# The residual added when the heads' slabs are kept, and half of the norm's sums made by VectorE

## The chip, the cores and the metric

The program runs on one core of a Trainium2 chip. The metric is the device time of one execution, in microseconds (us), taken as the median of several executions. The engines are named as the profile names them: PE is TensorE (matmuls), PEld its weight loads, DVE VectorE, ACT ScalarE, POOL GpSimd, SP SyncE, which here only issues DMAs.

## The reference

One layer of a hybrid decoder, for 272 prompt tokens (16 of them learned meta tokens) and 32 sample tokens (8 sequences of 4). All is float32. What matters here:

```
q, k, v, iq, ik, iw, p = split(x @ w_in)
a = sparse_attention(q, k, v, iq, ik, iw)             # 1024 channels
m = (pooled(p) @ w_pool) * pool_scale                 # 1024 channels
mix = concat([a, m]) @ w_out                          # 2048 channels, contraction over 2048
x1 = layer_norm(ALPHA * x + mix, ln1_g, ln1_b)        # ALPHA = 2 ** 0.25
f = w_down( silu(conv(x1 @ w_up)[gate]) * conv(x1 @ w_up)[val] )
y = layer_norm(ALPHA * x1 + f, ln2_g, ln2_b)
```

The keys and values of the sample tokens come from a paged cache. The norm needs the sum and the sum of squares of z = ALPHA * x + mix over the 2048 channels of each token.

## The kernel before

**Layout.** Channels lie on the 128 partitions, tokens along the free dimension. 2048 channels are 16 blocks of 128; NQ = 290 tokens are kept of 304. Each float32 operand of the large matmuls is split into a high part (ACT, `w_hi`) and the rest (DVE, `w_lo`, in `lo(n)`), and a product is three matmuls (`three`, L506 to L508).

**Chunks and slabs.** Weights stream in chunks of 512 KB (`raw`, a ring of 3, `load_chunk` on SP's queue). Chunk n of a slab gives four output blocks, one in each of four PSUM banks `G[:, 0..3]`. When a slab's last chunk has run, an engine moves the four banks away and counts each on `g_free`; the first matmul of the next slab into bank j waits for that count. Chunks are numbered through: 58 to 73 are the part of the output projection that contracts over m (four slabs, SL_M), 74 to 89 (AO to AO+15) the part that contracts over the heads a (four slabs, SL_A), and from 90 (UP0) on the up-projection.

**Attention around chunks 58 to 73.** Between these chunks PE does the attention: `TURN` lists the first five chunks and `FILL` the rest, each with the value units (1 MB of value cache each, 4 DMAs) applied after it. SP's queue loads the even units and the weight chunks in one fixed order, GpSimd's queue the odd units. `load_value_unit(u)` waits until an earlier unit has been used, so it holds up what stands behind it in SP's queue.

**The m slabs.** DVE copies the banks of slab SL_M + s to `z1` (`keep_m`, L1816), blocks 4s to 4s+3. The copies stand in DVE's order after `lo(f + 2)` of the slab's last chunk f (f = 61, 65, 69, 73).

**x times alpha.** `x_b`, the whole of x (four DMAs of 608 KB), is loaded at chunks 75, 77, 80 and 82 into the place of the split x. In the head slabs DVE does 16 times z = ALPHA * x + z (`add_x`, L2041), then subtracts a shift (block 0's mean over its partitions, `unshift` and `unshift_partial`), and at the end of each slab adds the banks to z (L2087).

**The norm's sums.** ACT squares the 16 blocks into `sq`. After chunk UP0, PE sums z (L957) and then the squares (L963) over partitions and blocks: 16 matmuls each, with 32 columns of ones as weights, four of them side by side in the four column groups of the array. ACT copies the first result out (`part_a`), DVE the second (`part_b`, L2096). After chunk UP0+1 PE spreads both over all partitions (`first_spread`, L971): it waits for part_a, then for part_b, and PE's queue is in order, so chunk UP0+2 waits behind. The up-projection itself runs on z scaled by ln1_g (`y_hi`, `y_lo`; `scaled_low`, L2017, makes y_lo on DVE), with the norm put in afterwards, so that PE need not wait for mean and variance. PE waits for y_lo two blocks at a time, and for `lo(n)` before each chunk n.

DVE's order behind the last head slab, which the prediction follows:

```
4 evictions (L2087) ; scaled_low(8..11) ; lo(UP0+2) ; scaled_low(12..15) ; lo(UP0+3)
wait part_mm >= 2 ; copy part_b ; lo(UP0+4)
```

Of the kernel before, what the change touches and what calls it, by code (L numbers as in the profile page):

```python
# [10 lines left out]
T = TP + TS  # L11
# [59 lines left out]
GATHERED = 11  # L71

# [37 lines left out]
def layer(nc, xT, w_iq, w_ik, w_in, w_out, w_up, w_down, kT_cache, v_cache, ik_cache, pages,  # L110
# [25 lines left out]
    x_b = put("x_b", [128, KB, T], f32, xr)  # L136
# [78 lines left out]
    sc = put("sc", [128, SEG])  # L215
# [5 lines left out]
    ik_d = put("ik_d", [128, T])  # L221
# [18 lines left out]
    with ExitStack() as ctx:  # L240
# [32 lines left out]
        s_masked, new_rep, x_added = sem("s_masked"), sem("new_rep"), sem("x_added")  # L273
# [120 lines left out]
        def _(sp):  # L394
# [41 lines left out]
            for i in range(32):  # L436
# [20 lines left out]
            for f, units in TURN:  # L457
                if f > 58:
                    load_chunk(f + RING)
                for u in units:  # L460
                    if u > 1 and u % 2 == 0:
                        load_value_unit(sp, SPE, u + 4)
            for i in range(3 * NH):
                f, units = FILL[i]
                if f is not None:
                    load_chunk(f + RING)
                for u in units:
                    if u + 4 < 32 and u % 2 == 0:
                        load_value_unit(sp, SPE, u + 4)
            for n in range(75, UP0 + RING):  # L470
                load_chunk(n)
                if n == 75:
                    sp.wait_ge(v_used, 32)
                    sp.wait_ge(on_done, 2)
                if n in (75, 77, 80, 82):
                    k = 4 * (75, 77, 80, 82).index(n)
                    sp.dma_start(x_b[:, k:k + 4, :].rearrange("p k t -> p (k t)"),
                                 xT[:, k * T:(k + 4) * T]).then_inc(x_in[4 + k // 4], 16)
# [24 lines left out]
        def _(pe):  # L503
# [448 lines left out]
            def first_sums():  # L952

                pe.wait_ge(g_free, 4 * SL_UP)
                for g in range(4):
                    for q in range(4):
                        mm = pe.matmul(A[32 * q:32 * q + 32, 1, 0:NQ], ones[:, 0:32], z1q[:, 4 * g + q, :],  # L957
                                       start=g == 0, stop=g == 3)
                mm.then_inc(part_mm, 1)
                pe.wait_ge(squared, KB)  # L960
                for g in range(4):
                    for q in range(4):
                        mm = pe.matmul(A[32 * q:32 * q + 32, 2, 0:NQ], ones[:, 0:32], sq[:, 4 * g + q, :],  # L963
                                       start=g == 0, stop=g == 3)
                mm.then_inc(part_mm, 1)
# [7 lines left out]
            def sums(z, tmp, slab, round_):  # L973

                n = z.shape[2]
                pe.wait_ge(z_gathered, GATHERED)
                pe.wait_ge(sq_gathered, GATHERED)
# [72 lines left out]
        def _(pool):  # L1050
# [38 lines left out]
            def gather(z, tmp):  # L1089

                for k in range(1, 12):
# [4 lines left out]
                    if k > 1:  # L1096
                        pool.wait_ge(z_gathered, k - 1)
                    pool.tensor_tensor(tmp[:, 1], z[:, 0] if k == 1 else tmp[:, 1], z[:, k], ALU.add).then_inc(z_gathered, 1)
                    pool.wait_ge(squared, KB + k + 1)
                    if k > 1:  # L1100
                        pool.wait_ge(sq_gathered, k - 1)
# [43 lines left out]
        def _(act):  # L1145
# [281 lines left out]
            def squares(g):  # L1427
                if g:
                    act.wait_ge(sq_gathered, 4 * g - 1)
# [21 lines left out]
            for f in range(AO, UP0):  # L1451
# [5 lines left out]
                if f == AO + 7:  # L1457
# [119 lines left out]
        def _(dve):  # L1577
# [232 lines left out]
            def keep_m(s, last):  # L1810
                for j in range(4):
# [4 lines left out]
                    dve.tensor_copy(z1[:, k, M0:T], G[:, j, 0:NQ]).then_inc(g_free, 1)  # L1816
# [216 lines left out]
            def unshift_partial(k):  # L2033
                dve.wait_ge(shift_kept, 1)
                dve.wait_ge(x_added, k + 1)
                dve.tensor_tensor(z1q[:, k], z1q[:, k], ln_a[:, 0], ALU.subtract).then_inc(prepared, 1)

            def add_x(k):
                dve.wait_ge(x_in[4 + k // 4], 32)
                dve.wait_ge(g_free, 4 * SL_A)  # L2040
                dve.scalar_tensor_tensor(out=z1q[:, k], in0=x_b[:, k, M0:T], scalar=ALPHA, in1=z1q[:, k],  # L2041
                                         op0=ALU.mult, op1=ALU.add).then_inc(x_added, 1)

            for f in range(AO, UP0):
                lo(f + 2)
                if f in (AO + 1, AO + 2):
                    for k in range(2 * (f - AO) - 2, 2 * (f - AO)):
                        add_x(k)
                if f == AO + 4:
                    for k in range(4, 8):  # L2050
                        add_x(k)
# [5 lines left out]
                if f == AO + 8:  # L2057
                    for k in range(8, 12):
                        add_x(k)
                if f == AO + 9:  # L2060
                    for k in range(8, 12):
                        unshift_partial(k)
                if f == AO + 10:
                    for k in range(12, 16):
                        add_x(k)
                if f == AO + 12:
                    for k in range(12, 16):
                        unshift_partial(k)
                if f == AO + 13:
                    dve.wait_ge(y_high, 1)  # L2070
                    dve.tensor_tensor(y_lo[:, :, NQ:NW].rearrange("p k c -> p c k"), ln1_sb[:],
                                      y_hi[:, :, NQ:NW].rearrange("p k c -> p c k").bitcast(f32),
                                      ALU.subtract).then_inc(y_low, 1)
                    for k in range(4):
                        scaled_low(k)
                if f == AO + 14:
                    for k in range(4, 8):
                        scaled_low(k)
                if f % 4 == 1:
                    s = (f - AO) // 4  # L2080
                    for j in range(4):
                        k = 4 * s + j
                        wait_tile(dve, SL_A + s, j, f)
                        dve.wait_ge(x_added, k + 1)
# [237 lines left out]
```

## Time and profile before

| | us |
|---|---|
| median of 3 runs | 1318.0 (1317.57 to 1318.89) |
| profiled execution, its time | 1318.8 |
| profiled execution, its span | 1317.1 |
| PE busy | 1294.1 (98%) |
| DVE busy | 788.5 (60%) |
| ACT busy | 600.9 (46%) |
| mean granted TensorE clock | 0.996 |

The span runs from the first to the last instruction in the trace; the execution's own time is 1.7 us longer. Busy times overlap, for the engines run side by side. Matmuls are pipelined: in a timeline each row's length holds the tail that the next matmul overlaps, so what a matmul costs is read from one start to the next.

### The profile page before, as it was taken

To read this page: it belongs to the slowest core of one execution; us is meant where nothing else is said; L and a number is where in the kernel's file an instruction comes from. 1 tells how busy PE (TensorE), PEld (TensorE's weight loads), DVE (VectorE), ACT (ScalarE), POOL (GpSimd) and SP (SyncE) were. 2 spreads that over 40 slices of the span, in tenths; PEclk is the share of its full clock that TensorE was granted. 3 is DMA by queue.
4 is the path that set the end of the run, shared out by engine and by line. 5 is a ranking of instruction groups with operands and counts; after the bars stand their busy time and mean duration, and the time that the engine had idled before them with its cause. 6 is when DMAs were issued, how large, how long until landed. Compare 5 with 4: busy or idle time off the path is not lost.

```text
span 1317.1 us, 25374 instructions
## 1 busy us (share of the span) xinstructions
PE 1294.1 (98%) x9676; PEld 1207.0 (92%) x9676; DVE 788.5 (60%) x1305; ACT 600.9 (46%) x981; POOL 189.5 (14%) x303
## 2 busy tenths in 40 slices
PE   9999999999999999999999999999999999999995
PEld 9988777776669999999999999999999999999995
DVE  5658877774437798765565566556556545443434
ACT  4443322343334566654554565455456333333434
POOL 4510000013210030110010001001000500120202
PEclk9999999999999999999999999999999999999998
DMA  8768999989977455565555555555555655555552
GB/s 273 240 205 305 309 375 364 274 286 363 362 279 254 141 158 163 158 172 166 166 156 175 163 158 173 165 166 154 175 164 156 201 162 162 171 162 163 165 169 72
DMA packets 99276, 271.50 MB, mean 206 GB/s; under 512 B 13161, under 2 KB 21682, under 8 KB 99026
## 3 DMA queue, kind: packets, MB, share of 16 engines
q1 hardware_dynamic: 83266, 221.86, 54.5%
q10 hardware_dynamic: 8464, 28.88, 6.5%
q0 software_dynamic: 7424, 19.15, 4.2%
q8 instruction: 76, 1.25, 0.4%
q14 instruction: 46, 0.38, 0.1%
HBM read 264.66 MB, written 5.18 MB: 205 GB/s over the span
## 4 chain that ended last, share of the span: by engine, by line
PE 91%; DMA 4%; DVE 2%; SPq 1%; issue 1%; ACT 1%; ACTq 0%; DVEq 0%
PE G L506 27%; PE G L507 27%; PE G L508 27%; PE A L865 2%; DMA k_ring<-in_kT_cache 2%; DMA raw<-in_w_iq 1%; PE A L680 1%; PE A L780 1%; SPq L332 1%; PE A L696 0%; DVE w_lo L1597 0%; DVE z L2013 0%; PE A L793 0%; SPq L311 0%; ACT w_hi L1162 0%
## 5 line engine op out<-in xcount | busy, mean ns | idle before, releaser
L1597 DVE TENSOR_TENSOR w_lo<-raw,w_hi 128x1024 fp32r<-128x1024 f32 (+1 forms) x352 | 433.9, 1233 | 385.4 <-ACT w_hi L1162 384.4
L1162 ACT ACTIVATE w_hi<-raw 128x1024 fp32r<-128x1024 f32 (+1 forms) x352 | 371.6, 1056 | 488.9 <-PE G L508 447.5
L506 PE MATMUL G<-x_hi,w_hi 128*128 128x290 f32 (+1 forms) x1664 | 499.9, 300 | 2.2 <-DVE w_lo L1597 1.1
L507 PE MATMUL G<-x_lo,w_hi 128*128 128x290 f32 (+1 forms) x1664 | 494.4, 297 | 0.0
L508 PE MATMUL G<-x_hi,w_lo 128*128 128x290 f32 (+1 forms) x1664 | 491.3, 295 | 0.0
L506 PEld LDWEIGHTS G<-x_hi,w_hi 128*128 128x128 f32 x1664 | 312.2, 188 | 10.7 <-issue 9.5
L507 PEld LDWEIGHTS G<-x_lo,w_hi 128*128 128x128 f32 x1664 | 313.9, 189 | 0.2
L508 PEld LDWEIGHTS G<-x_hi,w_lo 128*128 128x128 f32 x1664 | 312.0, 188 | 0.0
L506 PE MATMUL G<-h_hi,w_hi 128*128 128x288 f32 x704 | 208.6, 296 | 0.0
L507 PE MATMUL G<-h_lo,w_hi 128*128 128x288 f32 x704 | 207.7, 295 | 0.0
L508 PE MATMUL G<-h_hi,w_lo 128*128 128x288 f32 x704 | 207.0, 294 | 0.0
L508 PEld LDWEIGHTS G<-h_hi,w_lo 128*128 128x128 f32 x704 | 132.6, 188 | 0.0
L507 PEld LDWEIGHTS G<-h_lo,w_hi 128*128 128x128 f32 x704 | 132.1, 188 | 0.1
L506 PEld LDWEIGHTS G<-h_hi,w_hi 128*128 128x128 f32 x704 | 131.9, 187 | 0.1
L2126 DVE SCALAR_TENSOR_TENSOR conv<-u_ext,cp_sb,conv 128x304 f32<-128x304 f32 x176 | 90.2, 533 | 38.4 <-ACT conv L1517 35.3
L1133 POOL COPY c_state<-u_ext 128x36 f32<-128x36 f32 x44 | 13.3, 302 | 371.6 <-ACT u_ext L1503 328.9
L1110 POOL COPY u_ext<-c_state 128x32 f32<-128x32 f32 x44 | 36.4, 858 | 168.2 <-DVE conv L2126 123.2
L506 PE MATMUL G<-y_hi,w_hi 128*128 128x292 f32 x192 | 57.5, 299 | 0.4 <-DVE conv L2143 0.4
L507 PE MATMUL G<-y_lo,w_hi 128*128 128x292 f32 x192 | 56.9, 296 | 0.0
L508 PE MATMUL G<-y_hi,w_lo 128*128 128x292 f32 x192 | 56.8, 296 | 0.0
L1517 ACT ACTIVATE conv<-u_ext,cp_sb 128x304 f32<-128x304 f32 x88 | 51.4, 635 | 0.0
L506 PE MATMUL G<-m_hi,w_hi 128*128 128x290 f32 x128 | 40.3, 315 | 0.0
(347 smaller groups left out, 1364.6 us busy)
## 6 DMA issues: line engine op xcount, KB each, us to landing
raw<-in_w_up SPq DMA_DIRECT2D x176, 512.0 KB, 3.6
raw<-in_w_down SPq DMA_DIRECT2D x88, 512.0 KB, 3.6
k_ring<-in_kT_cache SPq DMA_DIRECT2D x128, 256.0 KB, 4.9
raw<-in_w_in ACTq DMA_DIRECT2D x48, 512.0 KB, 5.3
raw<-in_w_out SPq DMA_DIRECT2D x32, 512.0 KB, 6.7
v_ring_x<-in_v_cache SPq DMA_DIRECT2D x32, 256.0 KB, 5.5
v_ring_x<-in_v_cache POOLq DMA_DIRECT2D x28, 256.0 KB, 6.1
v_ring_p<-in_v_cache SPq DMA_DIRECT2D x20, 256.0 KB, 5.2
```

The costliest lines, as they stand in the source:

```text
L332: eng.dma_start(k_ring[:, UNIT * (u % 4) + i, :], kT_cache[bass.ds(r, 1)].rearrange("a p n -> p (a n)")).then_inc(k_in[u % 4], 16)
L506: pe.matmul(out, hi, xh, start=start, stop=False)
L507: pe.matmul(out, hi, xl, start=False, stop=False)
L508: return pe.matmul(out, lo, xh, start=False, stop=stop)
L680: mm = pe.matmul(A[32 * h:32 * h + 32, bank, :], q_pad[:, b, 2 * h:2 * h + 2, :], k_ring[:, slot:slot + UNIT, 128 * h:128 * h + 128], star ...
L865: mm = pe.matmul(A[32 * i:32 * i + 32, 2, :], p_tok[:, b // 4, b % 4, UNIT * u + i, :], value_slot(w, i), start=u == 0, stop=u == 3)
L1110: pool.tensor_copy(dst[:, :, :, 0:2], src).then_inc(ctx_put, 1)
L1133: pool.tensor_copy(dst, src[:, :, :, 0:2]).then_inc(tail_put, 1)
L1162: act.activation(w_hi[:, c, 0:width], raw[:, c, 0:width], ACT.Copy).then_inc(hi_done, 1)
L1517: act.activation(conv[:, j, 0:UO], u_ext[:, j, 0:UO], ACT.Identity, scale=cp_sb[:, t, 0:1], bias=cp_sb[:, t, 3:4]).then_inc(conv_a, 1)
L1597: dve.tensor_tensor(w_lo[:, c, 0:width], raw[:, c, 0:width], w_hi[:, c, 0:width].bitcast(f32), ALU.subtract).then_inc(lo_done, 1)
L2126: return dve.scalar_tensor_tensor(out=conv[:, j, 0:UO], in0=u_ext[:, j, w:w + UO], scalar=cp_sb[:, t, w:w + 1], in1=conv[:, j, 0:UO], op0= ...
```

## The change

The 16 additions `add_x` go. In their place `keep_m` does z = ALPHA * x + G instead of a copy, with x in four tiles `x_m` of 290 columns (148 KB each). They are loaded by 16 DMAs, four for each m slab, on SP's queue (`load_residual`), at the chunks 61, 63, 67 and 71. The first group waits for conditions under which the places of the tiles are free (`s_rsum` is the latest), the others until the slab before has been kept. DVE adds up the blocks 0 to 8 of z and of the squares (16 additions, `add_up`, most of them waiting for the one before), so `first_sums` has 8 matmuls for each sum instead of 16. The small y_hi and y_lo columns are made earlier, and the order of DVE's work in the head slabs and after them changes. The counts of the second norm's semaphores move by one, with no change in its work.

```diff
-    x_b = put("x_b", [128, KB, T], f32, xr)
+    x_m = [put(f"x_m{j}", [128, NQ], f32, o) for j, o in enumerate((sc_at, r7 + 704, r7 + 1888, ik_at))]
 # SP's queue
+            def load_residual(s):
+                if s:
+                    sp.wait_ge(g_free, 4 * (SL_M + s))
+                else:
+                    sp.wait_ge(s_rsum, 1)
+                    sp.wait_ge(rows_out, 16)
+                    sp.wait_ge(s_masked, 1)
+                for j in range(4):
+                    k = 4 * s + j
+                    sp.dma_start(x_m[j][:], xT[:, k * T + M0:k * T + T]).then_inc(x_in[4 + s], 16)
             for f, units in TURN:
                 if f > 58:
                     load_chunk(f + RING)
+                if f == 61:
+                    load_residual(0)
                 for u in units:
...
                 if f is not None:
                     load_chunk(f + RING)
+                if f in (63, 67, 71):
+                    load_residual((f - 59) // 4)
...
-                if n == 75:
-                    sp.wait_ge(v_used, 32)
-                    sp.wait_ge(on_done, 2)
-                if n in (75, 77, 80, 82):
-                    k = 4 * (75, 77, 80, 82).index(n)
-                    sp.dma_start(x_b[:, k:k + 4, :]..., xT[:, k * T:(k + 4) * T]).then_inc(x_in[4 + k // 4], 16)
 # TensorE
             def first_sums():
                 pe.wait_ge(g_free, 4 * SL_UP)
-                for g in range(4):
-                    for q in range(4):
-                        mm = pe.matmul(A[32 * q:32 * q + 32, 1, 0:NQ], ones[:, 0:32], z1q[:, 4 * g + q, :], ...)
-                mm.then_inc(part_mm, 1)
-                pe.wait_ge(squared, KB)
-                (the same for sq, into bank 2)
+                for acc, src, ready, squares_done, bank in ((1, z1q, z_gathered, 0, 1), (2, sq, sq_gathered, KB, 2)):
+                    pe.wait_ge(ready, 1)
+                    if squares_done:
+                        pe.wait_ge(squared, squares_done)
+                    for k in range(8, 16):
+                        q = 32 * (k % 4)
+                        mm = pe.matmul(A[q:q + 32, bank, 0:NQ], ones[:, 0:32], ln_a[:, acc] if k == 8 else src[:, k, :],
+                                       start=k < 12, stop=k >= 12)
+                    mm.then_inc(part_mm, 1)
 # VectorE, keep_m
-                    dve.tensor_copy(z1[:, k, M0:T], G[:, j, 0:NQ]).then_inc(g_free, 1)
+                    if j == 0:
+                        dve.wait_ge(x_in[4 + k // 4], 80)
+                    dve.scalar_tensor_tensor(out=z1[:, k, M0:T], in0=x_m[j][:], scalar=ALPHA, in1=G[:, j, 0:NQ],
+                                             op0=ALU.mult, op1=ALU.add).then_inc(g_free, 1)
 # VectorE, the head slabs
+            def add_up(src, acc, blocks, done):
+                for k in blocks:
+                    ins = dve.tensor_tensor(ln_a[:, acc], src[:, 0] if k == 1 else ln_a[:, acc], src[:, k], ALU.add)
+                    if k == FIRST_GATHERED:
+                        ins.then_inc(done, 1)
+                    else:
+                        then(ins)
   AO+1, 2, 4, 8, 10:  - add_x (16 in all)
   AO+4:   + the small y_lo columns (before at AO+13)
   AO+8, AO+10:  unshift_partial(8..11), (12..15) (before at AO+9, AO+12)
   AO+9:   + add_up(z1q, 1, range(1, 5), z_gathered)
   AO+12:  + add_up(z1q, 1, range(5, 9), z_gathered)
   AO+13:  + add_up(sq, 2, range(1, 5), sq_gathered)      - scaled_low(0..3)
   AO+14:  + scaled_low(0, 1), add_up(sq, 2, range(5, 7), sq_gathered)      - scaled_low(4..7)
             dve.wait_ge(g_free, 4 * SL_UP)
+            for k in range(2, 4):
+                scaled_low(k)
+            dve.wait_ge(squared, 9)
+            add_up(sq, 2, range(7, 9), sq_gathered)
+            for k in range(4, 8):
+                scaled_low(k)
+            lo(UP0 + 2)
             for k in range(8, 12):
                 scaled_low(k)
-            lo(UP0 + 2)
+            lo(UP0 + 3)
             for k in range(12, 16):
                 scaled_low(k)
-            lo(UP0 + 3)
             dve.wait_ge(part_mm, 2)
             dve.tensor_copy(ln_a[:, 4], A[:, 2, 0:NQ]).then_inc(part_b, 1)
```

## Rows read from the trace of the kernel before

**Rows 1.** The page: busy time of the engines, whole span.
```profile
PE 1294.1 (98%) x9676; PEld 1207.0 (92%) x9676; DVE 788.5 (60%) x1305; ACT 600.9 (46%) x981; POOL 189.5 (14%) x303
```

**Rows 2.** Waits of TensorE over the whole span, longest in total first.
```profile
PE A L680 <- DMA k_ring<-in_kT_cache: 1.6, 3, 0.9
...
PE A L560 <- POOL tiny L1053: 1.1, 1, 1.1
```

**Rows 3.** Timeline of TensorE, 444 to 456 us: start, length, engine, line, operation, releaser.
```profile
449.32 2.16 PE L957 MATMUL A<-z,ones 128*32 128x290 f32 x32
451.29 2.14 PE L963 MATMUL A<-sq,ones 128*32 128x290 f32 x32
453.36 0.40 PE L506 MATMUL G<-y_hi,w_hi 128*128 128x292 f32 x1
```

**Rows 4.** Timeline of TensorE, 455.8 to 476 us, the spread of the sums.
```profile
456.70 1.14 PE L971 MATMUL A<-ln_a,ones 128*128 128x290 f32 x4
457.46 0.51 PE L506 MATMUL G<-y_hi,w_hi 128*128 128x292 f32 x1
```

**Rows 5.** Timeline of VectorE, 425 to 470 us, around the norm.
```profile
442.51 1.81 DVE L2017 SCALAR_TENSOR_TENSOR y_lo<-z,ln_sb,y_hi 128x290 fp32r<-128x290 f32 x4
444.24 1.22 DVE L1597 TENSOR_TENSOR w_lo<-raw,w_hi 128x1024 fp32r<-128x1024 f32 x1
445.37 1.55 DVE L2087 TENSOR_TENSOR z<-G,z 128x290 f32<-128x290 f32 x4
446.95 1.82 DVE L2017 SCALAR_TENSOR_TENSOR y_lo<-z,ln_sb,y_hi 128x290 fp32r<-128x290 f32 x4
...
454.10 0.45 DVE L2096 COPY ln_a<-A 128x290 f32<-128x290 f32 x1
```

**Rows 6.** Timeline of VectorE, 262 to 300 us.
```profile
289.23 0.44 DVE L1742 TENSOR_TENSOR p_score<-p_score,p_work 104x272 f32<-104x272 f32 x1
289.70 0.30 DVE L1743 TENSOR_SCALAR p_score<-p_score 104x272 f32<-104x272 f32 x1
...
291.78 0.16 DVE L1933 RECIPROCAL stat<-stat 128x2 f32<-128x2 f32 x1
...
296.70 1.55 DVE L1816 COPY z<-G 128x290 f32<-128x290 f32 x4
```

**Rows 7.** Line L2041 of VectorE, alpha times x added: duration min/median/max.
```profile
L2041 DVE SCALAR_TENSOR_TENSOR z<-x_b,z x16: 452/456/459, 399.8 to 430.2; 128x290 f32<-128x290 f32 x16
```

**Rows 8.** Timeline of the SP queue, 262 to 312 us.
```profile
291.53 1.89 SPq L372 DMA_DIRECT2D v_ring_x<-in_v_cache  x4
293.46 0.43 SPq L400 DMA_DIRECT2D raw<-in_w_out  x1
295.44 2.15 SPq L372 DMA_DIRECT2D v_ring_x<-in_v_cache  x4
```

**Rows 9.** Timeline of TensorE, 284 to 312 us, the first slab boundary.
```profile
297.25 1.12 PE L855 MATMUL A<-v_tok,p_new 32*128 32x512 f32 x2
298.31 0.40 PE L506 MATMUL G<-m_hi,w_hi 128*128 128x290 f32 x1
```

**Rows 10.** DMA issues, 293.5 to 293.6 us: size, median us from issue to landing.
```profile
raw<-in_w_out SPq DMA_DIRECT2D x1, 512.0 KB, 6.6
```

**Rows 11.** DMA issues, 295.3 to 295.9 us, the same columns.
```profile
v_ring_x<-in_v_cache SPq DMA_DIRECT2D x1, 256.0 KB, 4.5
```

**Rows 12.** DMA issues, 297.2 to 297.25 us, the same columns.
```profile
v_ring_x<-in_v_cache SPq DMA_DIRECT2D x1, 256.0 KB, 7.9
```

**Rows 13.** DMA issues, 303.0 to 303.1 us, the same columns.
```profile
raw<-in_w_out SPq DMA_DIRECT2D x1, 512.0 KB, 12.3
```

**Rows 14.** Timeline of TensorE, 312 to 327 us, a value unit applied.
```profile
320.97 0.60 PE L865 MATMUL A<-v_ring_x,p_tok 128*32 128x512 f32 x2
```

**Rows 15.** Windows at the end: us, busy by engine (count), PEclk, DMA share, GB/s.
```profile
1302.00:1303.00 1.00, 0.85 (x6) 0.74 (x6) 0.51 (x2) 0.13 (x1) 0.79 (x1) 1.00 0.00 0
...
1305.50:1306.00 0.50, 0.00 (x0) 0.00 (x0) 0.50 (x2) 0.50 (x2) 0.50 (x2) 0.74 0.66 230
```

More of the change, by code:

```diff
@@ L71 @@
 GATHERED = 11
+FIRST_GATHERED = 8
 YS = 3
@@ L214, in layer @@
     v_tok = put("v_tok", [128, 3, 512])
-    sc = put("sc", [128, SEG])
+    sc_at = region(4 * SEG)
+    sc = put("sc", [128, SEG], f32, sc_at)
     r7 = region(2 * P_EXT * 4)
@@ L220, in layer @@
     swap = put("swap", [128, T], f32, r7 + 4 * SEG)
-    ik_d = put("ik_d", [128, T])
+    ik_at = region(4 * T)
+    ik_d = put("ik_d", [128, T], f32, ik_at)
+    x_m = [put(f"x_m{j}", [128, NQ], f32, o) for j, o in enumerate((sc_at, r7 + 704, r7 + 1888, ik_at))]
+    assert 1888 + 4 * NQ <= 8 * P_EXT
     rope_q = put("rope_q", [32, 2, T])
@@ L975, in sums @@
                 n = z.shape[2]
-                pe.wait_ge(z_gathered, GATHERED)
-                pe.wait_ge(sq_gathered, GATHERED)
+                pe.wait_ge(z_gathered, 1 + GATHERED)
+                pe.wait_ge(sq_gathered, 1 + GATHERED)
                 pe.matmul(A[0:32, 1, 0:n], ones[:, 0:32], tmp[:, 1, :], start=True, stop=False)
@@ L1428, in squares @@
                 if g:
-                    act.wait_ge(sq_gathered, 4 * g - 1)
+                    act.wait_ge(sq_gathered, 4 * g)
                 for q in range(4):
@@ L2034, in unshift_partial @@
                 dve.wait_ge(shift_kept, 1)
-                dve.wait_ge(x_added, k + 1)
+                dve.wait_ge(g_free, 4 * SL_A)
                 dve.tensor_tensor(z1q[:, k], z1q[:, k], ln_a[:, 0], ALU.subtract).then_inc(prepared, 1)
[L2038 to L2042, printed above, removed]
+            def add_up(src, acc, blocks, done):
[5 more added lines that the diff above has]
+                        then(ins)
+            dve.wait_ge(g_free, 4 * SL_A)
             for f in range(AO, UP0):
                 lo(f + 2)
-                if f in (AO + 1, AO + 2):
-                    for k in range(2 * (f - AO) - 2, 2 * (f - AO)):
-                        add_x(k)
                 if f == AO + 4:
-                    for k in range(4, 8):
-                        add_x(k)
+                    dve.wait_ge(y_high, 1)
+                    dve.tensor_tensor(y_lo[:, :, NQ:NW].rearrange("p k c -> p c k"), ln1_sb[:],
+                                      y_hi[:, :, NQ:NW].rearrange("p k c -> p c k").bitcast(f32),
+                                      ALU.subtract).then_inc(y_low, 1)
                 if f == AO + 5:
@@ L2058, in _ @@
                     for k in range(8, 12):
-                        add_x(k)
+                        unshift_partial(k)
                 if f == AO + 9:
-                    for k in range(8, 12):
-                        unshift_partial(k)
+                    dve.wait_ge(shifted, 4)
+                    dve.wait_ge(g_free, 4 * SL_A + 8)
+                    add_up(z1q, 1, range(1, 5), z_gathered)
                 if f == AO + 10:
                     for k in range(12, 16):
-                        add_x(k)
+                        unshift_partial(k)
                 if f == AO + 12:
-                    for k in range(12, 16):
-                        unshift_partial(k)
+                    dve.wait_ge(g_free, 4 * SL_A + 12)
+                    add_up(z1q, 1, range(5, 9), z_gathered)
                 if f == AO + 13:
[L2070 to L2074, printed above, removed]
+                    dve.wait_ge(squared, 8)
+                    add_up(sq, 2, range(1, 5), sq_gathered)
+                if f == AO + 14:
+                    for k in range(2):
                         scaled_low(k)
-                if f == AO + 14:
-                    for k in range(4, 8):
-                        scaled_low(k)
+                    add_up(sq, 2, range(5, 7), sq_gathered)
                 if f % 4 == 1:
```

18 lines of the change are left out of this document (4 added, 14 removed).

## The prediction, made before the change was run

> **What bounds the kernel now.** I read the page first: the reader is to see PE busy for 98% of the span, DVE for 60% and ACT for 46% [rows 1]. Then the list of PE's waits, to find stretches in which something else sets the pace. There is next to none: the largest entry of the list is 1.6 us over the whole program, the longest single pause 1.1 us, at the start [rows 2]. So PE's queue is the path. An edit gains only what it takes out of PE's order, and each microsecond for which PE is made to wait is lost. DVE's work that is removed or added counts only where PE stands behind it. Then the timelines of PE, DVE and SP's queue at the two places where PE meets the change: the norm, and the end of the first m slab. The stretch times below are those of the trace before.
>
> **The norm's sums on PE: what is removed.** The sum of z starts at 449.32, that of the squares at 451.29, the next chunk at 453.36 [rows 3]: 1.97 and 2.07 us, 4.04 together. Each is half as long with half the matmuls (four column groups side by side, four rounds become two): 2.02 us less.
>
> **The norm on DVE: what is added, and who waits.** The price of an addition that waits for the one before: the nearest row is an addition of 272 columns in such a chain, 289.23 to 289.70, start to start 0.47 [rows 6]; for 290 columns I take 0.49. A scaled_low costs (444.24 - 442.51) / 4 = 0.43, an eviction (446.95 - 445.37) / 4 = 0.395, a lo() 445.37 - 444.24 = 1.13 [rows 5]. Before, part_b is copied at 454.10 [rows 5], 2.6 us before PE spreads the sums at 456.70 [rows 4].
>
> Now the order after the change, from 442.51, where DVE went on with the work of AO+14: 2 scaled_low 0.87 and 2 chained additions 0.98 give 444.36 (before 444.24), lo 1.13, evictions from 445.5 to 447.1; 2 scaled_low 0.87, 2 additions 0.94: 448.9; 4 scaled_low 1.73, lo 1.13, 4 scaled_low 1.73, lo 1.13, 4 scaled_low 1.73: 456.35; part_b copied by 456.8 (0.45, as in [rows 5]). ACT's high parts, which the lo() need, are ready before by the times of the trace before. What makes DVE late: six more scaled_low (14 instead of 8) and two additions now stand behind the evictions.
>
> PE in the meantime: with the sums 2.02 shorter, the chunk UP0+1 starts at 451.35 and the spread could start at 456.70 - 2.02 = 454.7. It has to wait for part_b until 456.8. The spread of both sums took 0.76 before (456.70 to 457.46 [rows 4]); its second half is 0.38 and has still to run: chunk UP0+2 starts at about 457.2 instead of 457.46. Of 2.02 us **0.25 is left**; the other 1.8 become a wait of PE for DVE. Bounds: nothing is left if the chained additions and waits cost 0.25 more, and all 2.02 if part_b came by 455.0, which the rows of DVE's costs exclude unless DVE's order is not what it seems.
>
> The y_lo blocks and lo() come in time: blocks 2 and 3 at 448 for a chunk at 451.4, lo(UP0+2) at 451.8 for a chunk at about 457. The additions at AO+9 and AO+12 (2.0 us each) take the places of four additions of x and four subtractions of 0.39 each; a chunk of 24 matmuls lasts 456.70 - 453.36 = 3.3 us at most [rows 3, 4] and lo() 1.13, so DVE is full but not late, and w_lo is made nearly two chunks ahead. Removing 16 additions of x (0.456 us each [rows 7], 0.39 start to start, some 6.3 us) gains nothing: DVE waited there for ACT and PE. If that cover were gone each would count.
>
> **keep_m: the new wait.** A copy of a bank costs 0.39 start to start (1.55 for four [rows 6]), and a scalar_tensor_tensor of 290 columns 0.456 alone against 0.45 [rows 7, 5]: the operation is free. But before it DVE now waits for x_m. Follow the first slab. DVE comes to keep_m at 296.70 [rows 6]; PE does an attention product at 297.25 and starts the next slab's first matmul at 298.31 [rows 9], which needs bank 0 kept. When are the four x_m loads issued? In SP's queue they stand behind the weight chunk issued at 293.46; that one stands behind a value unit that SP could not issue before 291.53 [rows 8]. s_rsum comes at 291.8 + 0.2 [rows 6], so it holds nothing up. Chunk: 0.43 to issue; then four issues of about 0.4: 293.9 to 295.5, the last at about 295.1. From the first issue to 296.7 are 2.8 us.
>
> When do they land? Their neighbours in the same queue: the chunk of 293.46 took 6.6 us, to 300.1 [rows 10]; the value unit's first DMA, issued at 295.44, took 4.5, to 299.9 [rows 11]; a later DMA of that unit took 7.9 from 297.2 [rows 12]; a chunk issued in the thick of the loads took 12.3 [rows 13]. x_m stands between the chunk and that value unit. 0.59 MB is more than the 0.26 MB of the unit's first DMA, which landed at 299.9, so I put the last of the four at **301.0**, 5.9 us after its issue. Low bound: the latency of the nearest smaller DMA, 4.5: 299.6. High bound: 7.9: 303.0; the far bound is 12.3: 307.4.
>
> Then 0.5 for the wait to pass and the first bank to be moved: PE starts at 301.5 instead of 298.31, **3.2 us later**; bounds 1.8 and 5.2, far bound 9.6, and 0 if they land by 297.8. The other banks follow every 0.39 us, PE wants one every 0.8. All else in PE's order moves with it and nothing behind has slack to give back, for PE hardly waits there. Queued behind DVE's wait: lo(64), wanted only two chunks later; in SP's queue behind load_residual(1), which waits for the kept slab until about 303: value unit 12, which lands some 10 to 12 us later and is applied at 321 plus the pause [rows 14]. Both covered.
>
> The Trainium skill, "DMA: Bandwidth & Descriptors", section "Anatomy of one DMA", gives a fixed 2.0 us plus the bytes over 436 GB/s for one DMA. By it, as an estimate, the last x_m would land at 297.4 and PE would not wait: 1317.8. That fit is made for GpSimd's path and for one DMA by itself, and the trace disagrees here: 256 KB took 4.5 us, not 2.6 [rows 11].
>
> **The other three slabs.** Their x_m loads are issued one slab ahead, over 15 us before use; even 12.3 us hides. SP's queue is held for four issues, 1.6 us, each time; the value units behind are loaded four units ahead. Total bytes: 2.4 MB in place of 2.5, moved from the head slabs into the stretch that loads the value cache. I cost it at nothing; if a value unit came late, its lateness would count whole (bounds 0 and 1.6 each). Four loads and a wait leave SP's queue at chunk 75: hidden before, no gain.
>
> **The sum.** 1318.8 (the profiled execution's own time) + 3.2 - 0.25 = 1321.75. It stood 0.8 above the median of the runs, so for the median 1318.0 + 2.95 = **1321.0**, 0.22% slower. Its own range is 1319.5 to 1323.0 by the landing's bounds.
>
> **Rivals.**
> (B) The x_m loads are hidden: they land by 297.8. Then only 0.25 is gained: 1317.75. For it: each is only 148 KB, and four DMA issues need not drain in order. Against: none of the rows read there lands in less than 4.5 us. This is the case that ends on the other side; it is decided by the last landing, at 297.8.
> (C) The pause also costs clock. At the program's end the last matmuls run in the window from 1302 to 1303, at a granted clock of 1.00, and after that TensorE does nothing; the window 1305.5 to 1306 has 0.74, part of it at the lower level [rows 15]. Here the pause would be 3.1 us. At 1.2 GHz, half the speed, the chunk that follows takes up to 3.3 us more; half of that as the low bound: 1322.6 to 1324.3, I take 1323.5. Against: no pause in mid-program in this trace shows it, the longest being 1.1 us [rows 2]. The Trainium skill, "TensorE: Matmul & The Clock Gate", section "HAM oscillation", says that idle gaps between matmuls can send the array back to the low clock; the trace agrees for the end, and no row shows it inside.
> (D) The loads land as late as their latest neighbours, 10 to 12 us after issue: a pause of 7 to 9 us, about 1325.5.
> (E) part_b is not late and PE keeps all 2.02, with the pause of 3.2: 1319.2. Against: the order above.
> (F) Both B and E: 1316.0, still within 0.2%. A gain of over 0.2% would need something that no row shows.
>
> **How the numbers follow.** Forecast 0.47, B 0.12, C 0.20, D 0.10, E 0.06, F and the unforeseen 0.05. The range 1317.7 to 1324.8 leaves out D, F and a little of C. About 0.2% (2.6 us) is what a measurement here can tell from no change. Over 1320.6 lie two thirds of the forecast's case (a landing after 300.7), C and D: 0.61 slower. B, E and a third of the forecast: 0.34 the same. 0.05 faster.
>
> **What would show it.** In PE's waits: bank G of the m part waits for DVE z of keep_m, about 3 us, once; DVE's own list has x_m from the DMA, about 4.3 us. The DMA part: x_m with 5 to 6 us to landing in the first group. At the norm: 16 records instead of 32 in each sum, and a wait of about 1.8 us of L971's successor for the copy of part_b. I am wrong if PE's first matmul of the second m slab starts within 1 us of its old distance from the one before (landing), if the spread does not wait (DVE's order), or if the clock's row drops below 0.95 in that slice (C).

## The result, and the profile after

Median 1323.79 us (1320.97 to 1325.63, 8 runs) against 1318.69 us before (1317.57 to 1320.89, 8 runs in the same series). The ratio is 1.0035, 95% interval [1.0026, 1.0045]: the changed kernel is slower by 0.35%. Its profiled execution took 1323.68 us with a span of 1322.0, 4.9 us more than before.

The page of the changed kernel, engines and granted clock (compare [rows 1]):

```profile
PE 1294.7 (98%) x9644; PEld 1208.8 (91%) x9644; DVE 789.1 (60%) x1305; ACT 601.5 (45%) x981; POOL 191.1 (14%) x303
...
PEclk9999999998999999999999999999999999999998
```

PE has 32 instructions fewer and is busy 0.6 us longer. The clock's row has an 8 in the tenth slice, 297 to 330 us, which is where the first m slab ends. The waits of PE over the whole span, in the form of [rows 2] (total, times, longest):

```profile
PE G L519 <- DVE z L1829: 4.0, 1, 4.0
PE A L693 <- DMA k_ring<-in_kT_cache: 1.7, 2, 1.5
PE A L982 <- DVE ln_a L2116: 1.3, 1, 1.3
...
PE A L573 <- POOL tiny L1064: 1.1, 1, 1.1
```

Of the rows shown the first and the third are new: PE waits 4.0 us once for `keep_m` (L1829), and 1.3 us for the copy of `part_b` (L2116). Now the boundary behind the first m slab (the slabs that `keep_m` keeps are the m slabs, not the heads' slabs of the title), on the timeline of DVE in the changed kernel (start, length, then in brackets the idle time before it and its releaser):

```profile
295.05 1.23 DVE L1608 TENSOR_TENSOR w_lo<-raw,w_hi 128x1024 fp32r<-128x1024 f32 x1 [3.20 <-ACT w_hi L1173]
301.04 1.56 DVE L1829 SCALAR_TENSOR_TENSOR z<-x_m,G 128x290 f32<-128x290 f32 x4 [4.76 <-DMA x_m<-in_xT]
302.51 1.22 DVE L1608 TENSOR_TENSOR w_lo<-raw,w_hi 128x1024 fp32r<-128x1024 f32 x1
```

the timeline of the SP queue (compare [rows 8]):

```profile
290.81 1.88 SPq L376 DMA_DIRECT2D v_ring_x<-in_v_cache  x4
292.74 0.43 SPq L404 DMA_DIRECT2D raw<-in_w_out  x1
293.28 2.40 SPq L467 DMA_DIRECT2D x_m<-in_xT  x4
297.23 2.78 SPq L376 DMA_DIRECT2D v_ring_x<-in_v_cache  x4
```

the DMAs issued from 293 to 296 us (KB each, median us from issue to landing; compare [rows 10]):

```profile
x_m<-in_xT SPq DMA_DIRECT2D x4, 145.0 KB, 5.5
```

and the timeline of PE (compare [rows 9]):

```profile
296.56 1.12 PE L868 MATMUL A<-v_tok,p_new 32*128 32x512 f32 x2
301.64 0.58 PE L519 MATMUL G<-m_hi,w_hi 128*128 128x290 f32 x1 [3.96 <-DVE z L1829]
302.02 0.44 PE L520 MATMUL G<-m_lo,w_hi 128*128 128x290 f32 x1
302.26 0.44 PE L521 MATMUL G<-m_hi,w_lo 128*128 128x290 f32 x1
...
307.05 0.30 PE L520 MATMUL G<-m_lo,w_hi 128*128 128x290 f32 x1
...
309.68 0.50 PE L519 MATMUL G<-m_hi,w_hi 128*128 128x290 f32 x1
```

DVE is ready at 296.28 (301.04 - 4.76) and gets `x_m` only just before 301.04. PE's last matmul ends at 297.68, its next starts at 301.64. From the attention product to the slab's first matmul are 5.08 us where [rows 9] have 1.06: **4.02 us**. That is the forecast's wait. But then the matmuls start 0.24 us apart (302.02, 302.26) until 306.9, and 0.13 apart later. Here are the windows of the changed kernel (the columns of [rows 15]):

```profile
299.00:300.00 1.00, 0.00 (x0) 0.00 (x0) 0.00 (x0) 0.71 (x1) 0.00 (x0) 1.00 1.09 378
300.00:301.00 1.00, 0.00 (x0) 0.00 (x0) 0.00 (x0) 0.35 (x1) 0.80 (x2) 0.58 0.97 380
...
302.00:303.00 1.00, 1.00 (x6) 1.00 (x6) 1.00 (x3) 0.00 (x0) 0.45 (x1) 0.50 1.02 393
...
306.00:308.00 2.00, 2.00 (x10) 1.53 (x8) 0.00 (x0) 0.00 (x0) 0.00 (x0) 0.75 1.05 425
```

The granted clock was 1.00 (2.4 GHz) while PE stood idle up to 300, fell to 0.50 (1.2 GHz) between 300 and 301, and came back between 306 and 308, when PE had been at work again since 301.64. In between 21 of the chunk's 24 matmuls ran at half speed. From its first matmul to the next chunk's are 8.04 us (301.64 to 309.68). Before it was 5.67, from 298.31 in [rows 9] to this row of the kernel before:

```profile
303.98 0.50 PE L506 MATMUL G<-m_hi,w_hi 128*128 128x290 f32 x1
```

That is **2.37 us** on top of the pause. At the norm, the timeline of PE in the changed kernel (compare [rows 3, 4]):

```profile
451.88 0.37 PE L519 MATMUL G<-y_hi,w_hi 128*128 128x292 f32 x1 [0.20 <-DVE z L2101]
455.22 0.43 PE L974 MATMUL A<-ln_a,ones 128*32 128x290 f32 x1
...
457.31 0.40 PE L519 MATMUL G<-y_hi,w_hi 128*128 128x292 f32 x1
...
460.66 0.65 PE L982 MATMUL A<-ln_a,ones 128*128 128x290 f32 x2
462.56 0.76 PE L982 MATMUL A<-ln_a,ones 128*128 128x290 f32 x2 [1.25 <-DVE ln_a L2116]
462.94 0.52 PE L519 MATMUL G<-y_hi,w_hi 128*128 128x292 f32 x1
```

and that of DVE (compare [rows 5]):

```profile
459.19 1.23 DVE L1608 TENSOR_TENSOR w_lo<-raw,w_hi 128x1024 fp32r<-128x1024 f32 x1
460.32 1.82 DVE L2031 SCALAR_TENSOR_TENSOR y_lo<-z,ln_sb,y_hi 128x290 fp32r<-128x290 f32 x4
462.05 0.46 DVE L2116 COPY ln_a<-A 128x290 f32<-128x290 f32 x1
```

The sums last from 455.22 to 457.31, 2.09 us in place of 4.04. The spread has its first half at 460.66 and then waits 1.25 us for DVE's copy, as forecast.

The start of chunk UP0 is a good place to cut the trace: from there to the end of the span are 871.13 us before (1317.1 - 445.97) and 870.12 after (1322.0 - 451.88), so the norm gained 1.01. The span's 4.9 us are then: -0.69 of variation ahead of the boundary (the attention product starts at 296.56, before at 297.25, and at 295.1 to 296.7 in the nine other traces), +4.02 the pause, +2.37 the clock, +0.21 between there and UP0 (most of it the 0.20 that PE waits for the last slab's evictions), -1.01 behind UP0.

### The profile page after: what moved, and what is told of

The parts are those of the page before. It is cut to its first block, busy times and chain, and to the rows that moved or that the text cites. A ratio compares the mean times of both kernels' runs of the same rounds, so it can differ in the third digit from the quotient of the medians.

```text
span 1322.0 us, 25312 instructions
## 1 busy us (share of the span) xinstructions
PE 1294.7 (98%) x9644; PEld 1208.8 (91%) x9644; DVE 789.1 (60%) x1305; ACT 601.5 (45%) x981; POOL 191.1 (14%) x303
## 3 DMA queue, kind: packets, MB, share of 16 engines
q8 instruction: 76, 1.25, 0.4%
## 4 chain that ended last, share of the span: by engine, by line
PE 86%; issue 4%; DVE 3%; DMA 3%; POOLq 1%; SPq 1%; ACT 1%; POOL 0%; ACTq 0%; DVEq 0%
PE G L519 26%; PE G L520 26%; PE G L521 26%; PE A L878 2%; PE A L693 2%; DMA k_ring<-in_kT_cache 2%; POOLq L315 1%; PE A L793 1%; DVE w_lo L1608 1%; DVE y_lo L2031 1%; PE A L709 0%; POOL ik_a L1075 0%; DVE z L2027 0%; DMA x_m<-in_xT 0%; PE A L806 0%
```

## The experiments

"Before" and "changed" are the two kernels above. Theory A: the loss is the late first `x_m` loads, with the clock behind them. Theory B: the loss is spread, in DVE's work or in the traffic of the loads. Each ratio is to the kernel before in the same series, whose median moved between 1317.67 and 1318.69; where the medians of two series are compared, the ratios are the better guide.

| label | edit | median us (n) | ratio to before [95%] |
|---|---|---|---|
| (changed) | | 1323.79 (8) | 1.0035 [1.0026, 1.0045] |
| e1_warm | matmuls in the pause | 1320.73 (11) | 1.0022 [1.0013, 1.0031] |
| e2_residual_alone | residual part alone | 1324.3 (5) | 1.0047 [1.0033, 1.006] |
| e3_act_queue | first loads on ACT's queue | 1320.27 (11) | 1.0016 [1.0007, 1.0025] |
| e4_sp_ahead | first loads ahead in SP's queue | 1318.75 (11) | 1.0005 [0.9995, 1.0014] |
| e5_part_b | part_b copied earlier | 1322.2 (5) | 1.0035 [1.0022, 1.0049] |
| e7_early | first loads 50 us earlier | 1316.28 (11) | 0.9988 [0.9979, 0.9997] |
| e8_early_part_b | e7 and e5 | 1315.98 (11) | 0.9986 [0.9977, 0.9995] |
| e9_residual_early_alone | residual part alone, loads as e7 | 1317.52 (11) | 0.9997 [0.9988, 1.0006] |
| e10_late | first loads later | 1331.45 (4) | 1.0105 [1.0088, 1.0122] |

**e1_warm: the clock apart from the pause.** Sixteen matmuls, whose result nobody reads, keep PE at work while DVE waits:

```
                     new_values(0)
+                    for _ in range(16):
+                        pe.matmul(A[:, 0, 0:128], ones[:], ones[:], start=True, stop=True)
                 m_chunk(f)
```

> The changed kernel with 16 extra matmuls of 128x128 ones into an unused PSUM bank, put in TensorE's queue just ahead of chunk 62, where TensorE waits for VectorE's keep_m of the first m slab. They add arithmetic whose result is not used. The wait stays (about 4 us between the attention product and the first matmul of chunk 62, now mostly filled). Theory (wait plus clock): the granted clock stays at 1.00 and chunk 62 with what follows takes 5.7 us as before the change instead of 8.0, so the kernel gains about 2.4 us over the changed one and ends about 0.15 to 0.2% above the kernel before. Rival (the chunk behind the pause is slow because its weights or data come late, not by the clock): chunk 62 still takes 8 us, ratio 1.0035. Second rival (the extra matmuls just add their 3.4 us): ratio above 1.005.

The timeline of PE in e1:

```profile
296.61 3.84 PE L915 MATMUL A<-ones 128*128 128x128 f32 x32
301.11 0.37 PE L519 MATMUL G<-m_hi,w_hi 128*128 128x290 f32 x1 [0.66 <-DVE z L1831]
...
306.75 0.50 PE L519 MATMUL G<-m_hi,w_hi 128*128 128x290 f32 x1
```

and its window in which the changed kernel was at half speed:

```profile
302.00:304.00 2.00, 2.00 (x18) 2.00 (x17) 1.20 (x2) 0.00 (x0) 0.00 (x0) 1.00 1.02 390
```

The slab's first matmul comes 5.55 us after the attention product (from 295.56), no sooner than in the changed kernel (5.08), but the chunk behind it takes 5.64 us and not 8.04, at a clock of 1.00. The median is 3.1 us below the changed kernel's; by the ratios, each against before in its own series, 0.0013, or 1.7 us. That fits 2.4 for the chunk less the 0.5 by which it starts later. The chunk is not slow for want of its weights or data, and the clock is a loss of its own.

**e2_residual_alone: the residual part without the sums.** Before, with alpha times x added in `keep_m`, `x_b` and `add_x` gone; the norm as before:

```
-                    dve.tensor_copy(z1[:, k, M0:T], G[:, j, 0:NQ]).then_inc(g_free, 1)
+                    if j == 0:
+                        dve.wait_ge(x_in[4 + k // 4], 80)
+                    dve.scalar_tensor_tensor(out=z1[:, k, M0:T], in0=x_m[j][:], scalar=ALPHA, in1=G[:, j, 0:NQ],
+                                             op0=ALU.mult, op1=ALU.add).then_inc(g_free, 1)
...
+                if f == 61:
+                    load_residual(0)
...
-                    for k in range(4, 8):
-                        add_x(k)
```

> The kernel before with the residual part alone: x_m, its 16 loads on SP's queue and keep_m with alpha times x; the 16 additions of x gone, the norm's sums as before (16 matmuls each). Theory: the same pause of 3.5 to 4 us in front of chunk 62 and the same fall of the clock; the sums cost 4.0 us again instead of 2.1, but the spread no longer waits 1.3 us for part_b, so it is 0 to 0.5 us slower than the whole change: ratio 1.0035 to 1.004. Rival (the norm's new order is what makes the change slower): ratio at or below 1.001.

Waits of PE in e2:

```profile
PE G L517 <- DVE z L1829: 6.7, 1, 6.7
```

The whole loss is there without the sums. The ratio, 1.0047, is above the 1.0035 to 1.004 expected, and the pause above the 3.5 to 4 us. The loads are issued at the same place of SP's queue as in the changed kernel, yet PE waited 6.7 us and not 4.0: the last of the four took 8.5 us to land, in the changed kernel 5.9. So the pause varies between executions (3.4 in e5).

**e3_act_queue: the same loads on ACT's queue,** clear of what stands in SP's:

```
-                if f == 61:
-                    load_residual(0)
...
+                if i == 3:
+                    act.wait_ge(s_rsum, 1)
+                    act.wait_ge(rows_out, 16)
+                    act.wait_ge(s_masked, 1)
+                    for j in range(4):
+                        act.dma_start(x_m[j][:], xT[:, j * T + M0:j * T + T]).then_inc(x_in[4], 16)
```

> The changed kernel with only the first group of four x_m loads moved: issued from ScalarE's own DMA queue, ahead of its copy of the probabilities at chunk 61, as soon as the tiles are free, so that they stand behind no weight chunk or value unit. Theory: issued at about 290.5 to 292.5 us they land by 296 to 297; VectorE's wait is under 1 us, TensorE's pause under 0.5 us, the clock stays up; 5.5 to 6.5 us faster than the changed kernel, ratio 0.999 to 1.000. Rival (16 loads and fuller queues in the value stage slow it wherever they are issued): the pause moves elsewhere, ratio 1.002 to 1.004.

The timeline of ACT's queue in e3:

```profile
291.21 1.88 ACTq L1365 DMA_DIRECT2D x_m<-in_xT  x4
```

and the same four among the DMAs issued from 289 to 300 us (KB each, median us to landing):

```profile
x_m<-in_xT ACTq DMA_DIRECT2D x4, 145.0 KB, 6.2
```

They were issued 2 us earlier and took longer: the four landed 4.4 to 8.0 us after issue, the last at 300.6 against 300.9, and PE's pause was 4.0 again. This execution (1322.55) was the longest of its eleven, the median 2.3 below it. How long the pause was in the others no trace shows. But the mean granted clock was 0.994 in eight of the eleven, the traced one among them, against 0.995 or 0.996 in the kernel before, so the clock fell in most of them and the pause was not gone there. The ratio, 1.0016, lies between the two that were expected: by the ratios the other queue gave back 2.5 us in the median, and it did not shorten the pause in the run that was traced. The Trainium skill, "DMA: Bandwidth & Descriptors", section "Queues, rings and completion order", says that each DMA engine takes turns between queues, and also that a DMA's completion is counted only after that engine's earlier writes, across its queues. The first half alone would have these loads land early; the trace goes the way of the second, without proving it.

**e4_sp_ahead: the loads ahead of value unit 8 and weight chunk 64 in SP's queue.**

```
-                if f == 61:
+                if f == 60:
                     load_residual(0)
```

> The changed kernel with the first four x_m loads moved one step up in SP's queue: at chunk 60, ahead of value unit 8 (1 MB) and weight chunk 64 (0.5 MB), issued at about 291 to 292.6 us. Theory A (what is ahead in SP's own queue delays them): they land by 295 to 297, VectorE waits under 1 us, TensorE under 0.5 us, the clock stays up; ratio 0.999 to 1.0005. Theory B (the DMA engines are shared by all queues and a load lands with the whole backlog of that moment, as the last of the four did on ScalarE's queue: issued at 292.6, landed at 300.6): the last lands after 299, TensorE waits 2 to 3.5 us, ratio 1.0015 to 1.003.

The DMAs issued from 289 to 291.5 us in e4:

```profile
x_m<-in_xT SPq DMA_DIRECT2D x4, 145.0 KB, 3.1
```

and DVE's timeline in e4:

```profile
295.26 1.55 DVE L1829 SCALAR_TENSOR_TENSOR z<-x_m,G 128x290 f32<-128x290 f32 x4
302.40 1.23 DVE L1608 TENSOR_TENSOR w_lo<-raw,w_hi 128x1024 fp32r<-128x1024 f32 x1 [5.60 <-ACT w_hi L1173]
```

Ahead of the unit and the chunk the same loads are issued 3.7 us earlier (289.55 for 293.28) and take 3.1 us, not 5.5, and neither DVE nor PE waits for them. Whether they are faster by their place in the queue or by what else was under way just then, e4 does not separate. What they displaced is late instead: chunk 64 is issued at 294.94 (at 292.74 in the changed kernel), its `lo` comes at 302.40, and PE waits twice for the scores that DVE makes behind a `lo` (PE's list of waits, then the longer one on its timeline):

```profile
PE A L806 <- DVE prob L1969: 1.8, 2, 1.4
316.10 0.72 PE L806 MATMUL A<-ident,prob 50*64 50x50 f32 x5 [1.43 <-DVE prob L1969]
```

The first wait, 0.34 us, is behind chunk 64. The second, 1.43, is behind chunk 65, issued at 299.21 (at 297.64 before), under way for 10.9 us (9.7 before), its `lo` at 311.25. After it the clock fell here too (windows of e4, the columns of [rows 15]):

```profile
314.00:316.00 2.00, 0.67 (x8) 0.00 (x0) 0.86 (x4) 2.00 (x7) 0.00 (x0) 1.00 1.03 390
318.00:320.00 2.00, 2.00 (x11) 0.77 (x4) 0.00 (x0) 0.60 (x1) 0.89 (x2) 0.50 1.03 388
```

It was 0.50 from 317 to 327, while PE was at work again. From the first matmul of chunk 64 to that of chunk 65 are 18.56 us (310.11 to 328.67) where the kernel before has 12.34 and the changed one 12.35: 6.2 us, 1.4 of them the pause and the other 4.8 the clock. So this execution (1322.88) lost as much at another place as it gained at the first. It was the longest of its eleven, with a mean clock of 0.992; the others had 0.994 to 0.996. The median is even with before, as theory A expected: in most executions most of the loss is gone, but the queue's order moves part of it elsewhere, and a short pause there can cost as much as the long one did.

**e5_part_b: the copy of part_b ahead of eight scaled_low and a lo.**

```
             lo(UP0 + 2)
+            dve.wait_ge(part_mm, 2)
+            dve.tensor_copy(ln_a[:, 4], A[:, 2, 0:NQ]).then_inc(part_b, 1)
             for k in range(8, 12):
...
-            dve.wait_ge(part_mm, 2)
-            dve.tensor_copy(ln_a[:, 4], A[:, 2, 0:NQ]).then_inc(part_b, 1)
```

> The changed kernel with one move in VectorE's order: the copy of part_b stands right behind lo(UP0+2) instead of behind eight more scaled_low and lo(UP0+3). Theory: the spread no longer waits (1.25 us in the trace of the changed kernel), TensorE has the whole 2.0 us of the shorter sums; 1.2 us faster than the changed kernel, ratio 1.0025. Rival (the later scaled_low or lo(UP0+3) then come late and TensorE waits for them): no change against the changed kernel, ratio 1.0035.

The ratio is the changed kernel's, and its interval holds both of the values expected: too coarse for 1 us. The trace is not: PE no longer waits at the spread, and UP0 to UP0+2 takes 9.54 us (450.33 to 459.87) where the changed kernel took 11.06. But from UP0 to the end are 869.07 us against 870.12: of 1.52 us, 1.05 arrive. The difference is a wait further on, shown by PE's waits from 470 to 500 us in e5:

```profile
PE G L519 <- DVE conv L2163: 0.4, 1, 0.4
```

The kernel before has it too (0.4, for the same operation), and the changed kernel has none: with its spread late, PE comes to that point when DVE is nearly done.

**e7_early: the first four loads far ahead.** They are issued among the loads of the key cache, and two of the tiles lie where the rotary table was (`rope_q`), free once the keys are rotated:

```
+    x_m = [put(f"x_m{j}", [128, NQ], f32, o) for j, o in enumerate((sc_at, rope_at, rope_at + 1184, ik_at))]
...
-                    sp.wait_ge(s_rsum, 1)
+                    sp.wait_ge(k_roped, KVH)
...
+                if i == 27:
+                    load_residual(0)
...
-                if f == 61:
-                    load_residual(0)
```

> The changed kernel with the first four x_m loads issued some 40 us earlier on SP's queue (at chunk 53+RING of the value stage, ahead of value unit 0), made possible by other places for two tiles (the rotary table's, free since the keys were rotated). Theory: they land long before use, TensorE's pause at chunk 62 and the low clock behind it vanish together, 6.4 us; what is left is the norm, 0.2 to 0.4 us in TensorE's favour: ratio 0.9995 to 1.000. Rival (the residual in keep_m or the other 12 loads cost something of their own in the value stage): ratio 1.001 or more.

The timeline of SP's queue in e7:

```profile
240.00 3.35 SPq L450 DMA_DIRECT2D x_m<-in_xT  x4
```

that of DVE, with no idle time ahead of `keep_m`:

```profile
294.17 1.55 DVE L1830 SCALAR_TENSOR_TENSOR z<-x_m,G 128x290 f32<-128x290 f32 x4
```

and its waits of PE:

```profile
PE A L983 <- DVE ln_a L2117: 1.3, 1, 1.3
PE A L678 <- DVE junk L1785: 1.2, 4, 0.6
```

No wait for `keep_m` is left (the part_b wait of 1.3 us is), the clock stays at 1.00 in every window from 298 to 308, and the kernel is 6.2 us under the changed one by the ratios (7.5 by the medians of the two series) and 0.12% under before, a little better than the 0.9995 to 1.000 expected. Here the loads took 8.7 us in the median, and it cost nothing.

**e8_early_part_b: e7 with e5's move.**

> Both mends: x_m of the first slab early (as in the run before) and part_b copied right behind lo(UP0+2). Theory: TensorE has the shorter sums, about 2.0 us, and no wait instead: ratio 0.998 to 0.9990, the first version that is faster than the kernel before. Rival (a later wait for y_lo or w_lo takes it back): ratio 0.9995 to 1.000.

PE's timeline at the norm in e8:

```profile
454.48 1.14 PE L983 MATMUL A<-ln_a,ones 128*128 128x290 f32 x4
455.24 0.51 PE L520 MATMUL G<-y_hi,w_hi 128*128 128x292 f32 x1
```

and on the same timeline the wait further on:

```profile
475.23 0.37 PE L520 MATMUL G<-y_hi,w_hi 128*128 128x292 f32 x1 [0.35 <-DVE conv L2164]
```

This has the lowest median, 0.14% under before (interval 0.05 to 0.23%), as expected. Its trace is 0.96 us shorter than e7's from UP0 to the end (869.12 against 870.08), but 1.36 us longer ahead of UP0 (445.68 against 444.32), and the medians differ by only 0.3. That e8 beats e7 is therefore shown by the traces behind UP0 and not by the times.

**e9_residual_early_alone: e7 with the norm's sums as before.**

```
-                    for k in range(8, 16):
-                        q = 32 * (k % 4)
...
+                for g in range(4):
+                    for q in range(4):
+                        mm = pe.matmul(A[32 * q:32 * q + 32, 1, 0:NQ], ones[:, 0:32], z1q[:, 4 * g + q, :],
+                                       start=g == 0, stop=g == 3)
```

> The kernel before with the residual part alone and its first loads early: the 16 additions of x gone from VectorE in the head slabs, norm as before. Theory: VectorE's additions were hidden, so nothing is gained and nothing lost: ratio 0.9995 to 1.0005. Rival (the additions were on the path somewhere): ratio 0.998 or less. Second rival (x loads in the value stage cost): 1.001 or more.

Even with before (0.9988 to 1.0006). With its loads in time, the residual part by itself shows neither a cost nor a gain beyond that interval: the 16 additions that DVE no longer makes were covered, and from UP0 to the end nothing changed (871.21 us, table below).

**e10_late: a dose with the sign turned.** The first loads go behind value unit 10 in SP's queue:

```
-                if f == 61:
-                    load_residual(0)
                 for u in units:
                     if u > 1 and u % 2 == 0:
                         load_value_unit(sp, SPE, u + 4)
+                if f == 61:
+                    load_residual(0)
```

> A dose test with the sign turned: the changed kernel, with the issue of the first four x_m loads put behind value unit 10 in SyncE's queue in place of ahead of it. Theory A (the first loads land late for the output projection's first chunk, and the clock falls with the pause) expects the pause of TensorE ahead of chunk 62 to grow from 4.0 us to 6 to 10 us, the granted clock to go to 0.50 behind it again, and the ratio to before to be 1.005 to 1.009 where the changed kernel has 1.0035. Theory B (the loss is in the work of VectorE around the norm, or spread over the loads' shares of the queues, and the first loads' time has little to do with it) expects the ratio to stay at 1.002 to 1.005.

The timeline of PE in e10:

```profile
307.69 0.58 PE L519 MATMUL G<-m_hi,w_hi 128*128 128x290 f32 x1 [11.28 <-DVE z L1829]
308.06 0.45 PE L520 MATMUL G<-m_lo,w_hi 128*128 128x290 f32 x1
...
315.71 0.50 PE L519 MATMUL G<-m_hi,w_hi 128*128 128x290 f32 x1
```

The pause is 11.3 us and the time more than theory A allowed; B is refuted. The attention product stands at 295.29, so the distance to the slab's first matmul is 12.40, 7.32 more than in the changed kernel, and the span is 6.0 longer. The chunk behind the pause takes 8.02 us, as long as behind the pause of 4 us: the clock's price did not grow with the pause. It is not fixed either. Behind the pauses of 3.4 us (e5), 4.0 (changed), 4.0 (e3), 6.7 (e2) and 11.3 (e10) the chunk took 8.00, 8.04, 7.19, 7.47 and 8.02 us, 1.5 to 2.4 more than 5.67.

**The norm, over all traces.** From the first matmul of chunk UP0 to the end of the span, each worked out as above:

| part_b | kernels | us |
|---|---|---|
| sums as before | before, e2, e9 | 871.13, 871.19, 871.21 |
| sums halved, copy late | changed, e1, e3, e4, e7, e10 | 870.12, 870.06, 870.11, 870.09, 870.08, 870.08 |
| sums halved, copy early | e5, e8 | 869.07, 869.12 |

Within a group they agree to 0.08 us, so the steps of 1.1 and 1.0 us are real although the ratios' intervals, about 0.001 each way, are too wide for them. The medians show the first step too: e9 and e7, in the same series, differ by 1.24 us. The second, from e7 to e8, they do not.

## Why the prediction held, and where it was off

The forecast was 1321.0 with a range to 1324.8; measured 1323.8. Slower was right, by the mechanism of the forecast and with rival C on top of it. Against before in its own series the loss is 5.1 us where 2.95 were forecast. In the span the terms are: pause 0.82 more than forecast, clock 2.37 more, norm 0.55 better, and 0.69 of variation ahead of the boundary. That the errors of pause and norm nearly cancel is luck.

**keep_m and its wait: right.** The last of the four loads was forecast for 301.0, 5.9 us after its issue; it took 5.9 (the four 5.5 in the median), and DVE went on at 301.04. In e2 the last took 8.5, so that the forecast met this execution so closely is in part luck. PE's pause cost 4.02 us and not 3.2, inside the bounds of 1.8 and 5.2: PE stood 0.7 and DVE 0.4 us further ahead in this run and so waited longer for the same moment. The size varies: 3.4, 4.0, 4.0 and 6.7 us in the traces of e5, changed, e3 and e2. e7 and e10 show the cause, for the sign and the size of the loss follow the issue of these four loads.

**Rival C, the clock: the term that was mis-sized.** The mechanism stood in the prediction as a rival with a chance of 0.20 and 1323.5 us, and the sum left it out at zero. It came, with 2.37 us, inside its own bounds of 1.6 and 3.3, and it is most of what the forecast missed. By the prediction's own third sign, the clock's row below 0.95 in that slice, its main case was wrong here: the row has an 8. It was no accident of one execution: the mean granted clock was 0.993 or 0.994 in all eight, and 0.995 or 0.996 in every execution of the kernel before in the later series and in each of e1, e7, e8 and e9. What spoke against it was the absence of a row: no pause of the trace before was longer than 1.1 us [rows 2], so that trace had no row for a pause of 3. Only the end of the program came near it [rows 15], and it said yes. The better reading was that a pause of 3 us lies nearer to that row than to one of 1.1; even a pause of 1.43 us had the low clock behind it in e4. The Trainium skill, "TensorE: Matmul & The Clock Gate", section "HAM oscillation", says that waits between matmuls inside a kernel send the array back to the low clock, and here the trace agrees: clock 0.50 from 301 to 306.

**The sums: right in the order, too low in the sum.** DVE's order was forecast almost to the tenth: set against UP0's start, 5.91 us later than before, the copy of part_b started at 456.14 (forecast 456.35) and UP0+2 at 457.03 (forecast 457.2). PE waited 1.25 us there, not 1.8. But the count stopped at UP0+2 with 0.25 of 2.02 us left. UP0+2 gained 0.43, and behind it came 0.58 more, 0.4 of it PE's wait for DVE's `conv`, present before and absent after. The other 0.2 behind it I did not trace. Against that stands 0.20 before UP0, the wait for the last evictions, which I had not priced. Net 0.8 us.

**The other three slabs and DVE's relief: right.** The later loads took up to 10.4 us and no wait for them appears; e9 puts the whole residual part at nothing once the first four are early.

**Rivals B, D, E.** B (hidden loads) is what e7 makes true: it is 1.6 us under before by its ratio (1.4 by the medians) where B gave 0.25. Of the difference 0.55 is the norm's larger gain; the rest is within the interval, 1.2 us each way, and I did not trace it. D (10 to 12 us to land, a pause of 7 to 9) did not happen in the changed kernel, though the pause of 6.7 in e2, with its loads at the same place in the queue, comes near it; e10's goes beyond it. E (part_b not late) is excluded by the wait of 1.25 us.

## What to carry to other kernels

When a computation is moved forward in time, its inputs' loads move into that stretch's traffic: look up there, in the same queue, how long a DMA takes from issue to landing, and issue the first one at least that far ahead, behind nothing that may be late. Price a pause of the bottleneck engine by what the clock does behind it as well, and let the nearest row of similar length decide, not the absence of pauses in a well-filled trace; look in the trace for that clock behind the short pauses too. Work saved ahead of a later wait on another engine is worth only what that wait leaves over, so follow the order to the next wait before writing down the gain.

## What the runs showed of the hardware

- Behind pauses of TensorE of 3.4 to 11.3 us (changed, e2, e3, e5, e10) the granted clock was 0.50, and the chunk behind took 7.19 to 8.04 us where 5.67 is normal; the longest pause had no higher price than that of 4.0. Filled with unneeded matmuls (e1) the same gap left the clock at 1.00.
- In e4 the clock was 0.50 from 317 to 327 us behind a pause of 1.43, with TensorE at work on the attention; it cost some 4.8 us.
- Four loads of 145 KB each took 3.1 us in the median ahead of a value unit and a weight chunk in the queue, 5.5 behind them, 6.2 issued 2 us earlier on another engine's queue, 8.0 behind a second value unit (e10), and 8.7 among the key loads.
